# Norm tiles double-buffered, scores issued ahead of PV, and elementwise work moved to GpSimd in a diffusion block's mixer

## The chip, the cores and the metric

The kernel runs on all eight cores of one Trainium2 chip (trn2). Each core holds half of one batch element's sequence and its own copy of the weights; the cores don't talk to each other. The metric is device time in microseconds of the slowest core. The engines are TensorE (PE), VectorE (DVE), ScalarE (ACT), GpSimd (POOL) and the DMA-issuing SyncE (SP).

## The reference

Two layers over a latent stream (4 x 4096 tokens of width 1024) and a context stream (4 x 256). Every layer is FFN, mixer, FFN; every sub-layer begins with an RMSNorm whose result is scaled and shifted per channel. Cut to the mixer:

```python
def norm_modulate(x, g, shift, scale):
    return rmsnorm(x, g) * (1 + scale) + shift

def mix_latent(n, kc, vc, w_in, w_pool, pool_scale, sink, w_out, cos, sin):
    u, q, k, v = jnp.split(n @ w_in, [POOL_WIDTH, MIX_WIDTH, MIX_WIDTH + KV_WIDTH], axis=-1)
    pool_out = pool_mixer(u, w_pool, pool_scale)      # centred means over 2, 4, 8, 16 tokens, then a 128x128 map
    q = apply_rope(q.reshape(B, T, N_HEADS, HEAD_DIM), cos, sin)        # 8 heads of 64
    k = apply_rope(k.reshape(B, T, N_KV_HEADS, HEAD_DIM), cos, sin)     # 2 key/value heads
    attn_out = latent_attention(q, k, v, kc, vc, sink)   # window of 128 each side, all context keys, a sink logit
    return jnp.concatenate([pool_out, attn_out], axis=-1) @ w_out

h = h + mx[:, 5] * mix_latent(norm_modulate(h, ...), ...)    # the context stream likewise in layer 0
```

## The kernel before

**Layout.** The hidden state `hT` stays in SBUF in float32, channels on partitions (8 groups `k` of 128), 2560 token columns: 2048 of the core's own, a halo and 256 of context. Work goes by tiles of 512 columns. Some tiles cross from latent to context columns; there `colset_ranges` splits each elementwise operation in two or three.

**Order.** There is no planner: the `Sched` class appends each operation to its engine's list in program order, and each engine runs its list in order. A wait is put ahead of an operation for the last writer of what it reads and for the last writer and the readers of what it overwrites. So the place of a call in the Python text sets each engine's queue. `barrier` makes every engine wait for all.

**The norm.** `norm_mod` first calls `rstd_of`: for each `k` ScalarE squares (L344) into one of four buffers and TensorE sums over partitions with a matrix of ones into bank `pss` (L346); then ScalarE's root (L348) and VectorE's reciprocal in place (L350) give `rstd`. Then for each `k` VectorE multiplies hT by the channel's scale and by `rstd` (L364) into one of two float32 buffers `tmp_s`, and ScalarE adds the shift and writes bfloat16 (L367).

**The mixer** (`mix`) has three stages with a barrier between them, and normalises the same columns again in each, into one buffer `nTt`. P: for each tile the norm, then four blocks of eight matmuls into `pa[0]`, `pa[1]` by turns, evacuated by ScalarE (L466) and VectorE (L468) by turns; after all tiles the pooling. KV: the norm, keys and their rotated copy into `pa`, `pb` (two groups of 8 matmuls for each `g`), rope as two multiplications and an addition on VectorE (L524, L526, L528) through one pair `rt`, then values into `py` with copies on ScalarE (L536). Q, by tiles: the norm; queries in four chunks `c` of 16 matmuls with rope on VectorE (L561, L563, two L567) into `qz`; attention in items (128 queries, one `g`), each with five key blocks (two for context queries): scores into one of three banks, exponential on ScalarE (L601) into one of six `PT`, then PV into one of two banks, a reciprocal (L612) and two multiplications (L618) on VectorE; at last the output projection `wou` in eight groups `d` with residual updates on VectorE (L376). `mm` records every matmul at L111 or L113, and `dma` every transfer at L131. Layer 0 has five tiles in each stage (the fifth Q tile has 384 columns); layer 1 has five in P (the last of 128) and in KV (the last of 384), and four in Q.

Of the kernel before, what the change touches and what calls it, by code (L numbers as in the profile page):

```python
# [178 lines left out]
def build(upto="final", dump=False):  # L179
# [3 lines left out]
    with es:  # L183
# [259 lines left out]
        def mix(l):  # L443
# [67 lines left out]
            S.dma("pool", "d_w", wkv, win[l, :, :, 512:WCA], writes=[("wkv",)])  # L511
            S.op("dve", lambda e: e.memset(Vaug[:, :, :, 64:128], 1.0), writes=[("Vaug",)])
            kvcols = [(0, 512), (512, 512), (1024, 512), (1536, 512), (2048, 384) if last else (2048, 512)]
            for (c0, n) in kvcols:
# [4 lines left out]
                for g in range(2):
                    S.mm(pa[g][:, 0:n], [(wkv[:, k, g * 128:(g + 1) * 128], nTt[:, k, 0:n]) for k in range(8)],  # L520
                         reads=[("wkv",)] + nk, writes=[("pa", g)])
                    S.mm(pb[g][:, 0:n], [(wkv[:, k, 256 + g * 128:256 + (g + 1) * 128], nTt[:, k, 0:n]) for k in range(8)],
# [5 lines left out]
                    S.op("dve", lambda e, g=g, n=n, c0=c0: e.tensor_tensor(kT[:, g, c0:c0 + n], rt[0][:, 0:n], rt[1][:, 0:n], ALU.add),  # L528
                         reads=[("rt", 0), ("rt", 1)], writes=[("kT", g, c0)])
                for tb in range(n // 128):  # L530
# [18 lines left out]
            pst = [pb[0], pb[1], py[0]]  # L549
            pvb = [py[1], pmisc]  # L550
            for (c0, n) in qtiles:
                norm_mod(c0, n, 1, lambda k, o2, m: nTt[:, k, o2:o2 + m], lambda k: [("nTt", k)])
                S.dma("sp", "d_cs", cst[:, 0, 0:n], cosT[:, c0:c0 + n], writes=[("cs", 0)])
                S.dma("sp", "d_cs", cst[:, 1, 0:n], sinT[:, c0:c0 + n], writes=[("cs", 1)])
                nk = [("nTt", k) for k in range(8)]
                for c in range(4):
# [13 lines left out]
                for qb in range(n // 128):  # L570
# [12 lines left out]
                    for g in range(2):  # L583
                        pts = []
                        for (kb, mb, mbkey) in kbs:
                            si = cnt["st"] % 3
                            cnt["st"] += 1
                            stp = pst[si]
                            stkey = [("pb", 0), ("pb", 1), ("py", 0)][si]
                            pairs = []  # L590
                            rd = [("qz", 4 * g + hh) for hh in range(4)]
                            if mb is not None:
                                pairs.append((ident, mb, stp[:, :], True, False))
                                rd += [("ident",), mbkey]
                            for hh in range(4):
                                pairs.append((kT[:, g, kb * 128:(kb + 1) * 128], qz[:, 4 * g + hh, qs],
                                              stp[:, hh * 128:(hh + 1) * 128], mb is None, (mb is None) or hh == 3))
                            S.mm(stp[:, :], pairs, reads=rd, writes=[stkey])
                            pti = cnt["pt"] % NPT
                            cnt["pt"] += 1  # L600
                            S.op("act", lambda e, stp=stp, pti=pti: e.activation(PT[pti], stp[:, :], AF.Exp, scale=0.125),  # L601
                                 reads=[stkey], writes=[("PT", pti)])
                            pts.append((kb, pti))
                        pvi = cnt["pv"] % 2
                        cnt["pv"] += 1
                        pvp = pvb[pvi]
                        pvkey = [("py", 1), ("pmisc",)][pvi]
                        pairs = [(Vaug[:, kb, g, :], PT[pti]) for (kb, pti) in pts]
                        pairs.append((sinkl[0:1, :], esink[0:1, g, :]))
                        S.mm(pvp[:, :], pairs, reads=[("Vaug",), ("sinkl",), ("esink",)] + [("PT", pti) for (_, pti) in pts],  # L610
                             writes=[pvkey])
# [225 lines left out]
```

How the kernel before makes its waits and increments, by code:

```python
    def _waits(self, eng, d):  # L72
        seen = self.seen[eng]
        for s, v in d.items():
            if seen.get(s, 0) < v:
                seen[s] = v
                h = self.sems[s]
                self.ops[eng].append(lambda e, h=h, v=v: e.wait_ge(h, v))
# [10 lines left out]
    def op(self, eng, fn, reads=(), writes=()):  # L89
        self._waits(eng, self._deps(reads, writes))
        sname = "s_" + eng
        h = self.sem(sname)
        self.cnt[sname] += 1
        ev = (sname, self.cnt[sname])
        self.ops[eng].append(lambda e, fn=fn, h=h: fn(e).then_inc(h, 1))
        self.nins[eng] += 1
        self._commit(ev, reads, writes)
# [1 line left out]
    def mm(self, out, pairs, reads, writes, start=True, stop=True):  # L99
# [1 line left out]
        h = self.sem("s_pe")  # L101
        self.cnt["s_pe"] += 1
        ev = ("s_pe", self.cnt["s_pe"])
        n = len(pairs)
        for i, pr in enumerate(pairs):
            l, r = pr[0], pr[1]
            o_i = pr[2] if len(pr) > 2 else out
            st_i = pr[3] if len(pr) > 3 else (start and i == 0)
            sp_i = pr[4] if len(pr) > 4 else (stop and (i == n - 1))
            if i == n - 1:
                self.ops["pe"].append(lambda e, l=l, r=r, o_i=o_i, st_i=st_i, sp_i=sp_i: e.matmul(o_i, l, r, start=st_i, stop=sp_i).then_inc(h, 1))
            else:
                self.ops["pe"].append(lambda e, l=l, r=r, o_i=o_i, st_i=st_i, sp_i=sp_i: e.matmul(o_i, l, r, start=st_i, stop=sp_i))
        self.nins["pe"] += n
```

## Time and profile before

| | |
|---|---|
| median of 2 runs | 4055.96 us (4055.59 to 4056.34) |
| the profiled execution's own time | 4058.16 us |
| its span, core 5, the slowest | 4056.6 us (all cores 4038.8 to 4056.6) |
| TensorE's mean granted clock | 0.887 to 0.894 by core |

The profiled execution stands for the kernel: its time is 0.05% above the median. Times in the rows are us from the start of core 5's span unless marked ns. A "busy" TensorE is not TensorE at its peak; the granted clock, as a share of 2.4 GHz, says at which of its two levels (1.2 and 2.4 GHz) it ran in the mean. The name behind an arrow in square brackets is what ended the engine's idle time before that instruction.

### The profile page before, as it was taken

Reading aid. Unit: us, or ns where it says so; the run is one execution under the profiler, and the core shown is the slowest. Engines: PE = TensorE matmul, PEld = TensorE weight load, DVE = VectorE, ACT = ScalarE, POOL = GpSimd, SP = SyncE. Lnnn points to the kernel's source line nnn. Section 1 sums busy time; section 2 is a strip of 40 time slices with the busy share of each in tenths; the row PEclk is TensorE's granted clock in tenths of the full one; section 3 lists DMA queues with packets and bytes.
Section 4 is the critical chain, followed back from the end, with each engine's and each line's share of the span. In section 5 each row is a group of like instructions: output and inputs, shape, how many; then the busy total and the mean of one; then the engine's idle time right before and its main releaser. Section 6 shows DMA issues by size and latency. Waiting matters only on the chain.

```text
span 4056.6 us, 50844 instructions; the slowest of 8 cores (4038.8 to 4056.6 us)
## 1 busy us (share of the span) xinstructions
PE 3137.0 (77%) x17596; PEld 1563.3 (39%) x17596; DVE 1416.6 (35%) x1863; ACT 1075.5 (27%) x1956; POOL 215.9 (5%) x408
## 2 busy tenths in 40 slices
PE   1798999645466665998997998997554666699996
PEld 0354555322133332554553454553222333244442
DVE  0323221233456655113122223222334666513114
ACT  0313110244433333112111212111433333412112
POOL 1110000000000000110110000000000000000000
PEclk9899999866678887999998999998766888899998
DMA  8463433201210001653552232333012000143443
GB/s 183 64 113 62 79 62 60 40 1 29 42 22 6 7 3 30 110 98 65 100 96 53 49 65 46 65 68 62 1 29 54 8 6 6 21 75 63 82 72 115
DMA packets 75963, 224.19 MB, mean 55 GB/s; under 512 B 9156, under 2 KB 14532, under 8 KB 74184
## 3 DMA queue, kind: packets, MB, share of 16 engines
q0 software_dynamic: 63328, 192.24, 28.0%
q1 hardware_dynamic: 12392, 28.70, 2.2%
q8 instruction: 153, 2.51, 0.2%
q14 instruction: 90, 0.74, 0.1%
HBM read 404.74 MB, written 8.39 MB: 102 GB/s over the span
## 4 chain that ended last, share of the span: by engine, by line
PE 69%; DVE 10%; ACT 10%; issue 6%; DMA 4%; ACTq 0%; DVEq 0%; SPq 0%; POOL 0%; POOLq 0%
PE ps L113 59%; PE ps L111 10%; ACT arena L367 4%; DVE arena L350 4%; DVE arena L364 4%; ACT arena L601 3%; DVE arena L612 1%; ACT arena L344 1%; DMA arena<-wmod 1%; DMA arena<-win 1%; DMA arena<-cT 1%; DMA arena<-wab 1%; ACT arena L348 1%; ACT L348 1%; DVE arena L633 0%
## 5 line engine op out<-in xcount | busy, mean ns | idle before, releaser
L113 PE MATMUL ps<-arena 128*128 128x512 bf16 (+3 forms) x15132 | 2852.2, 334 | 682.4 <-ACT arena L367 350.3
L113 PEld LDWEIGHTS ps<-arena 128*128 128x128 bf16 x15132 | 1359.3, 101 | 1956.5 <-issue 871.7
L111 PE MATMUL ps<-arena 128*128 128x512 bf16 (+3 forms) x2464 | 820.9, 343 | 220.8 <-ACT arena L344 155.4
L415 DVE TENSOR_TENSOR arena<-arena,ps 128x512 bf16<-128x512 f32 (+2 forms) x484 | 291.8, 603 | 1151.2 <-PE ps L111 1116.1
L413 ACT ACTIVATE arena<-ps 128x512 f32<-128x512 f32 (+2 forms) x484 | 255.9, 529 | 1170.5 <-PE ps L111 1163.3
L111 PEld LDWEIGHTS ps<-arena 128*128 128x128 bf16 x2464 | 247.1, 100 | 519.9 <-issue 392.1
L376 DVE SCALAR_TENSOR_TENSOR arena<-ps,arena 128x512 f32<-128x512 f32 (+3 forms) x288 | 174.4, 620 | 617.4 <-PE ps L111 617.4
L367 ACT ACTIVATE arena<-arena 128x512 bf16<-128x512 f32 (+3 forms) x488 | 289.3, 617 | 266.6 <-DVE arena L364 260.8
L344 ACT ACTIVATE arena<-arena 128x512 bf16<-128x512 f32 (+3 forms) x440 | 220.3, 582 | 516.9 <-PE ps L111 301.0
L364 DVE SCALAR_TENSOR_TENSOR arena<-arena 128x512 f32<-128x512 f32 (+3 forms) x488 | 285.2, 620 | 70.2 <-ACT arena L367 61.1
L612 DVE RECIPROCAL arena<-ps 64x512 f32<-64x512 f32 x70 | 235.2, 3361 | 84.4 <-PE ps L111 83.9
L350 DVE RECIPROCAL arena<-arena 128x512 f32<-128x512 f32 (+3 forms) x55 | 169.2, 3076 | 268.1 <-ACT arena L348 268.1
L601 ACT ACTIVATE arena<-ps 128x512 bf16<-128x512 f32 x334 | 171.7, 606 | 165.4 <-PE ps L111 165.3
L131 POOL DMA_DIRECT2D arena<-wab x176 | 93.8, 534 | 1664.3 <-DVE arena L376 850.9
L131 POOL DMA_DIRECT2D arena<-wmod x144 | 76.7, 534 | 681.8 <-PE ps L111 668.1
L468 DVE CAST arena<-ps 128x512 bf16<-128x512 f32 (+1 forms) x36 | 24.6, 684 | 168.5 <-PE ps L111 168.5
L131 POOL DMA_DIRECT2D arena<-wo x64 | 33.9, 531 | 739.5 <-PE ps L111 739.3
L618 DVE TENSOR_TENSOR arena<-ps,arena 64x256 bf16<-64x256 f32 x140 | 58.5, 418 | 15.6 <-DVE arena L618 0.9
L413 ACT ACT_TABLE_LOAD x8 | 10.3, 1283 | 168.3 <-PE ps L111 168.3
L454 ACT ACT_TABLE_LOAD x2 | 2.6, 1283 | 193.7 <-DMA arena<-sinkrow 193.7
L601 ACT ACT_TABLE_LOAD x9 | 11.5, 1283 | 151.8 <-PE ps L111 151.8
L567 DVE TENSOR_TENSOR arena<-arena 64x512 bf16<-64x512 f32 (+1 forms) x72 | 48.4, 672 | 4.9
(31 smaller groups left out, 264.8 us busy)
## 6 DMA issues: line engine op xcount, KB each, us to landing
arena<-wab POOLq DMA_DIRECT2D x176, 512.0 KB, 5.8
arena<-wo POOLq DMA_DIRECT2D x64, 704.0 KB, 6.4
arena<-wmod POOLq DMA_DIRECT2D x144, 256.0 KB, 5.7
arena<-xT SPq DMA_DIRECT2D x8, 1280.0 KB, 24.7
outT<-arena SPq DMA_DIRECT2D x32, 256.0 KB, 2.3
arena<-cosT SPq DMA_DIRECT2D x17, 256.0 KB, 2.6
arena<-sinT SPq DMA_DIRECT2D x17, 256.0 KB, 2.9
arena<-win POOLq DMA_DIRECT2D x2, 2048.0 KB, 19.2
```

The lines of the kernel that those rows point to most:

```text
L111: self.ops["pe"].append(lambda e, l=l, r=r, o_i=o_i, st_i=st_i, sp_i=sp_i: e.matmul(o_i, l, r, start=st_i, stop=sp_i).then_inc(h, 1))
L113: self.ops["pe"].append(lambda e, l=l, r=r, o_i=o_i, st_i=st_i, sp_i=sp_i: e.matmul(o_i, l, r, start=st_i, stop=sp_i))
L131: self.ops[eng].append(lambda e: e.dma_start(out=out, in_=in_).then_inc(h, 16))
L344: S.op("act", lambda e, k=k, si=si: e.activation(sqr[si][:, 0:n], hT[:, k, c0:c0 + n], AF.Square), reads=hkeys(k, c0, n), writes=[("sq", si)])
L350: S.op("dve", lambda e: e.reciprocal(rstd[:, 0:n], rstd[:, 0:n]), reads=[("rstd",)], writes=[("rstd",)])
L364: S.op("dve", lambda e, k=k, a=a, m=m, t=t, off=off, tmp=tmp: e.scalar_tensor_tensor(tmp[:, 0:m], hT[:, k, a:a + m], Amod[:, i_norm, k, t: ...
L367: S.op("act", lambda e, k=k, m=m, t=t, off=off, tmp=tmp: e.activation(dst(k, off, m), tmp[:, 0:m], AF.Identity, bias=modraw[:, shift_i * 8 ...
L376: S.op("dve", lambda e, a=a, m=m, t=t, o2=o2: e.scalar_tensor_tensor(hT[:, d, a:a + m], pst[1][:, o2:o2 + m], gate[:, i_norm, d, t:t + 1], ...
L413: S.op("act", lambda e, pi=pi, n=n: e.activation(sa_s[pi][:, 0:n], pa[pi][:, 0:n], AF.Silu), reads=[("pa", pi)], writes=[("sa", pi)])
L415: S.op("dve", lambda e, pi=pi, n=n, j=j, off=off: e.tensor_tensor(gTb[:, j, off:off + n], sa_s[pi][:, 0:n], pb[pi][:, 0:n], ALU.mult), rea ...
L601: S.op("act", lambda e, stp=stp, pti=pti: e.activation(PT[pti], stp[:, :], AF.Exp, scale=0.125), reads=[stkey], writes=[("PT", pti)])
L612: S.op("dve", lambda e, pvp=pvp: e.reciprocal(rcp[64:128, :], pvp[64:128, :]), reads=[pvkey], writes=[("rcp",)])
```

## The change

In P and KV there are two norm buffers, `nTt` and the new `nTt2`, and `tile_norm` of the next tile is called ahead of this tile's matmuls. In Q there is one buffer still; the next tile's norm is called between attention and the output projection. Attention's items of a tile are listed first; then the first two score blocks of the next item are issued ahead of this item's PV, and the rest behind it. `PT` has eight buffers instead of six, and the reciprocal's buffer `rcp` becomes `rt[0]`. In the mixer the norm's multiplication goes to GpSimd (`eng="pool"`), as do the rope additions of keys and queries. The per-channel scale moves from the multiplication into ScalarE's shift pass, which is so for every norm, those of the FFN too, where the multiplication stays on VectorE. The semaphore names of some DMAs in the text change, which has no effect (`dma` overrides them).

```diff
-        NPT = 6
+        NPT = 8
-        rcp = alloc(F32, [512], dma=True)
+        rcp = rt[0]
+        nTt2 = A.view(MQ + 16384, BF16, [8, 512])
...
-        def norm_mod(c0, n, i_norm, dst, dst_keys):
+        def norm_mod(c0, n, i_norm, dst, dst_keys, eng="dve"):
...
-                    S.op("dve", lambda e, k=k, a=a, m=m, t=t, off=off, tmp=tmp: e.scalar_tensor_tensor(
-                        tmp[:, 0:m], hT[:, k, a:a + m], Amod[:, i_norm, k, t:t + 1], rstd[:, off:off + m], ALU.mult, ALU.mult),
+                    S.op(eng, lambda e, k=k, a=a, m=m, off=off, tmp=tmp: e.tensor_tensor(
+                        tmp[:, 0:m], hT[:, k, a:a + m], rstd[:, off:off + m], ALU.mult),
...
-                        dst(k, off, m), tmp[:, 0:m], AF.Identity, bias=modraw[:, shift_i * 8 + k, t:t + 1], scale=1.0),
+                        dst(k, off, m), tmp[:, 0:m], AF.Identity, bias=modraw[:, shift_i * 8 + k, t:t + 1],
+                        scale=Amod[:, i_norm, k, t:t + 1]),
...
+            nbuf = [nTt, nTt2]
+            def tile_norm(ti, c0, n):
+                nb = nbuf[ti % 2]
+                norm_mod(c0, n, 1, lambda k, o2, m: nb[:, k, o2:o2 + m], lambda k: [("nTt", ti % 2, k)], eng="pool")
+            tile_norm(0, *pcols[0])
+            for ti, (c0, n) in enumerate(pcols):
+                if ti + 1 < len(pcols):
+                    tile_norm(ti + 1, *pcols[ti + 1])
+                nb = nbuf[ti % 2]
...
+            tile_norm(0, *kvcols[0])
+            for ti, (c0, n) in enumerate(kvcols):
+                if ti + 1 < len(kvcols):
+                    tile_norm(ti + 1, *kvcols[ti + 1])
...
-                    S.op("dve", lambda e, g=g, n=n, c0=c0: e.tensor_tensor(kT[:, g, c0:c0 + n], rt[0][:, 0:n], rt[1][:, 0:n], ALU.add),
+                    S.op("pool", lambda e, g=g, n=n, c0=c0: e.tensor_tensor(kT[:, g, c0:c0 + n], rt[0][:, 0:n], rt[1][:, 0:n], ALU.add),
...
+            def q_norm(c0, n):
+                norm_mod(c0, n, 1, lambda k, o2, m: nTt[:, k, o2:o2 + m], lambda k: [("nTt", k)], eng="pool")
+            def emit_scores(item, sel):      # scores and exponentials of the item's key blocks kbs[sel]
...
+            def emit_pv(item):               # PV of the item, reciprocal, two multiplications
...
+            def emit_wout(c0, n):            # output projection and residual updates
...
+            q_norm(*qtiles[0])
...
-                        S.op("dve", lambda e, c=c, n=n, hf=hf, rows=rows: e.tensor_tensor(
+                        S.op("pool", lambda e, c=c, n=n, hf=hf, rows=rows: e.tensor_tensor(
                             qz[rows, 2 * c + hf, 0:n], rt[0][rows, 0:n], rt[1][rows, 0:n], ALU.add),
...
+                emit_scores(items[0], slice(0, None))
+                for ii, item in enumerate(items):
+                    if ii + 1 < len(items):
+                        emit_scores(items[ii + 1], slice(0, 2))
+                    emit_pv(item)
+                    if ii + 1 < len(items):
+                        emit_scores(items[ii + 1], slice(2, None))
+                if ti + 1 < len(qtiles):
+                    q_norm(*qtiles[ti + 1])
+                emit_wout(c0, n)
```

## Rows read from the trace of the kernel before

**Rows 1.** The page's busy time, share of the span and instructions of each engine.
```profile
PE 3137.0 (77%) x17596; PEld 1563.3 (39%) x17596; DVE 1416.6 (35%) x1863; ACT 1075.5 (27%) x1956; POOL 215.9 (5%) x408
```

**Rows 2.** The page's chain that ended last, by line.
```profile
PE ps L113 59%; PE ps L111 10%; ACT arena L367 4%; DVE arena L350 4%; DVE arena L364 4%; ACT arena L601 3%; DVE arena L612 1%; ACT arena L344 1%; DMA arena<-wmod 1%; DMA arena<-win 1%; DMA arena<-cT 1%; DMA arena<-wab 1%; ACT arena L348 1%; ACT L348 1%; DVE arena L633 0%
```

**Rows 3.** Stretches: us, busy (instructions) of PE, PEld, DVE, ACT, POOL; clock, DMA, GB/s.
```profile
760.00:881.00 121.00, 49.31 (x169) 17.54 (x170) 54.18 (x69) 62.97 (x111) 0.00 (x0) 0.68 0.11 18
...
945.20:1095.40 150.20, 74.10 (x360) 31.28 (x360) 71.59 (x92) 62.30 (x121) 0.89 (x1) 0.67 0.12 27
1095.40:1570.00 474.60, 305.62 (x1672) 141.43 (x1672) 291.12 (x297) 161.01 (x288) 4.08 (x7) 0.83 0.09 17
2816.40:2926.00 109.60, 50.79 (x173) 18.38 (x174) 45.13 (x53) 52.64 (x95) 0.00 (x0) 0.69 0.11 20
...
2974.80:3117.60 142.80, 71.89 (x352) 31.16 (x352) 66.81 (x84) 57.16 (x112) 0.90 (x1) 0.68 0.12 27
3117.60:3504.40 386.80, 257.26 (x1428) 117.62 (x1428) 241.94 (x229) 131.96 (x233) 1.42 (x2) 0.86 0.09 17
```

**Rows 4.** Timeline of one P tile: start, us, engine, line, operation [idle before].
```profile
785.53 4.26 ACT L344 ACTIVATE arena<-arena 128x512 bf16<-128x512 f32 x8
...
794.76 1.42 DVE L364 SCALAR_TENSOR_TENSOR arena<-arena 128x512 f32<-128x512 f32 x2
...
802.15 3.14 PE L113 MATMUL ps<-arena 128*128 128x512 bf16 x7 [11.73 <-ACT arena L367]
...
809.55 2.71 ACT L344 ACTIVATE arena<-arena 128x512 bf16<-128x512 f32 x5
```

**Rows 5.** The chain in order of time, KV stage: start, us, piece.
```profile
979.33 3.37 DVE arena L350
...
1064.91 3.36 DVE arena L350
```

**Rows 6.** Stretches of one Q tile, columns as in the stages' table.
```profile
1180.00:1196.40 16.40, 16.09 (x67) 6.90 (x68) 5.59 (x9) 0.00 (x0) 0.00 (x0) 0.88 0.00 1
1196.40:1212.40 16.00, 2.10 (x7) 0.48 (x5) 9.59 (x10) 9.69 (x14) 0.00 (x0) 0.65 0.00 1
1212.40:1229.20 16.80, 16.75 (x65) 7.02 (x66) 8.96 (x13) 0.00 (x0) 0.00 (x0) 0.83 0.00 0
1229.20:1275.00 45.80, 28.21 (x225) 14.72 (x223) 35.46 (x27) 23.79 (x45) 0.00 (x0) 0.98 0.04 13
```

**Rows 7.** Timeline of VectorE in attention, two items each of two tiles.
```profile
1245.48 3.36 DVE L612 RECIPROCAL arena<-ps 64x512 f32<-64x512 f32 x1 [0.65 <-PE ps L111]
...
1250.54 3.36 DVE L612 RECIPROCAL arena<-ps 64x512 f32<-64x512 f32 x1 [0.65 <-PE ps L111]
...
1530.60 3.36 DVE L612 RECIPROCAL arena<-ps 64x512 f32<-64x512 f32 x1
...
1535.11 3.36 DVE L612 RECIPROCAL arena<-ps 64x512 f32<-64x512 f32 x1
```

**Rows 8.** Groups by line and shape: count, busy us, mean ns, idle before.
```profile
L364 DVE SCALAR_TENSOR_TENSOR arena<-arena 128x512 f32<-128x512 f32 x296 | 209.5, 749 | 33.6 <-ACT arena L367 29.3 <-DVE arena L350 0.3 <-DVE arena L364 0.3
L367 ACT ACTIVATE arena<-arena 128x512 bf16<-128x512 f32 x296 | 205.0, 722 | 196.1 <-DVE arena L364 195.9 <-issue 0.2
L350 DVE RECIPROCAL arena<-arena 128x512 f32<-128x512 f32 x46 | 154.2, 3353 | 238.2 <-ACT arena L348 238.2
...
L466 ACT CAST arena<-ps 128x512 bf16<-128x512 f32 x35 | 20.5, 586 | 73.6 <-PE ps L111 73.6
...
L528 DVE TENSOR_TENSOR arena<-arena 128x512 bf16<-128x512 f32 x18 | 12.5, 692 | 1.9
...
L536 ACT CAST arena<-ps 128x128 bf16<-128x128 f32 x39 | 10.4, 266 | 108.1 <-PE ps L111 108.1
...
L180 POOL MEMSET const-float32-1.0<- 128x1 f32 x1 | 0.1, 98 | 0.0
...
L284 DVE MEMSET arena<- 128x2 f32 x1 | 0.1, 60 | 0.0
```

More of the change, by code:

```diff
@@ new lines, in emit_scores @@
+            def emit_scores(item, sel):
+                (qs, g, kbs, pts) = item
+                for (kb, mb, mbkey) in kbs[sel]:
+                    si = cnt["st"] % 3
+                    cnt["st"] += 1
+                    stp, stkey = pst[si], pstk[si]
+                    pairs = []
+                    rd = [("qz", 4 * g + hh) for hh in range(4)]
+                    if mb is not None:
+                        pairs.append((ident, mb, stp[:, :], True, False))
+                        rd += [("ident",), mbkey]
+                    for hh in range(4):
+                        pairs.append((kT[:, g, kb * 128:(kb + 1) * 128], qz[:, 4 * g + hh, qs],
+                                      stp[:, hh * 128:(hh + 1) * 128], mb is None, (mb is None) or hh == 3))
+                    S.mm(stp[:, :], pairs, reads=rd, writes=[stkey])
+                    pti = cnt["pt"] % NPT
+                    cnt["pt"] += 1
+                    S.op("act", lambda e, stp=stp, pti=pti: e.activation(PT[pti], stp[:, :], AF.Exp, scale=0.125),
+                         reads=[stkey], writes=[("PT", pti)])
+                    pts.append((kb, pti))
@@ new lines, in emit_pv @@
+            def emit_pv(item):
+                (qs, g, kbs, pts) = item
+                pvi = cnt["pv"] % 2
+                cnt["pv"] += 1
+                pvp, pvkey = pvb[pvi], pvk[pvi]
+                pairs = [(Vaug[:, kb, g, :], PT[pti]) for (kb, pti) in pts]
+                pairs.append((sinkl[0:1, :], esink[0:1, g, :]))
+                S.mm(pvp[:, :], pairs, reads=[("Vaug",), ("sinkl",), ("esink",)] + [("PT", pti) for (_, pti) in pts],
+                     writes=[pvkey])
+                S.op("dve", lambda e: e.reciprocal(rcp[64:128, :], pvp[64:128, :]), reads=[pvkey], writes=[("rt", 0)])
+                for hf in range(2):
+                    i0v = pvp[0:64, :].rearrange("p (c t q) -> p c t q", c=2, t=2)[:, :, hf, :]
+                    i1v = rcp[64:128, :].rearrange("p (c t q) -> p c t q", c=2, t=2)[:, :, hf, :]
+                    ov = aot[64 * hf:64 * hf + 64, 2 * g:2 * g + 2, qs]
+                    S.op("dve", lambda e, i0v=i0v, i1v=i1v, ov=ov: e.tensor_tensor(ov, i0v, i1v, ALU.mult),
+                         reads=[pvkey, ("rt", 0)], writes=[("aot", 2 * g), ("aot", 2 * g + 1)])
@@ L583, in mix @@
                     for g in range(2):
[L584 to L611, printed above, removed]
@@ L620, in mix @@
[L620 to L626 removed]
+                        items.append((qs, g, kbs, []))
```

63 lines of the change are left out of this document (27 added, 36 removed).

## The prediction

> **What bounds the kernel now.** I read the busy totals first [rows 1]: TensorE is busy for 77% of the span, VectorE for 35%, ScalarE for 27%, and GpSimd for 5%, nearly all of it DMA issues. The chain that ended last then says what the other 23% is [rows 2]: beside the matmul lines stand the three instructions of the norm, each about 4%: the products on VectorE (L364), the shift on ScalarE (L367), the reciprocal (L350). The table of stretches says where [rows 3]. The six rows are the three mixer stages of layer 0, then of layer 1: projection P 121 and 110 us, keys and values KV 150 and 143, queries and attention Q 475 and 387. In P and KV TensorE is busy for half of the time or less and its granted clock averages under 0.7 of full speed. Those six stretches are all that the pipelining touches, some 1,385 us.
>
> One P tile shows why [rows 4]: squares from 785.53, first product at 794.76, and TensorE starts only at 802.15 after 11.73 us idle. From the first square to that start is a chain of 16.6 us: 9.2 to the first product, then eight product and shift pairs. Nothing of the next tile begins before 809.55. KV has the same form with a longer gap [rows 5]: reciprocals 28.5 us apart ((1064.91 - 979.33) / 3), so 16.6 of chain and 11.9 of matmuls. A Q tile takes 95 us [rows 6]: output projection 16.4, then 16.0 with TensorE busy for 2.1 (the norm), query projection 16.8 at clock 0.83, attention 45.8. In attention one reciprocal starts every 5.06 us and VectorE idles 0.65 before each [rows 7]; so VectorE is all but the bound there. In layer 0's last tile, whose items mostly have two key blocks, they are 4.51 apart without a gap: one reciprocal of 3.36 and the two multiplications behind it.
>
> **The disputed price: GpSimd's elementwise work.** The eight products of each mixer norm and all rope additions go to GpSimd. The trace has no such instruction there. Below, the nearest row is the same work on VectorE, 0.69 us for an addition of 512 columns (0.75 for the product now in use); above, the slowest 512-column row is the reciprocal, 3.35 [rows 8]. A price under VectorE's is excluded by the only operation both engines do: a memset of one or two elements takes 98 ns on GpSimd and 60 on VectorE. That ratio on 0.69 gives 1.13; I take p = 1.2, with something for the hand-off, since the lower end is the same work and the upper one is not. Ends kept: 0.69 and 3.35.
>
> **P stage.** Of a tile's norm on ScalarE and GpSimd, the chain becomes 9.2 + 8p + 0.8 = 19.6 us, 3.0 more. What the prefetch hides is decided by queue order: the next tile's norm is issued ahead of this tile's matmuls, so ScalarE's evacuation of block 0 stands behind the whole next norm. TensorE does blocks 0 and 1, then block 2 waits for bank 0. After the chain come evacuation 0.59 [rows 8], block 2 cold at 3.5 (seven matmuls took 3.14 after idle [rows 4]), evacuation 0.59, hand-offs 0.3: 5.0 us until the next squares, where 7.4 stood (802.15 to 809.55). With block 2 warm it would be 3.3. So 10 chains x 3.0 - 8 gaps x 2.4 = +11 us: P gains nothing.
>
> **KV stage.** ScalarE has only four 0.27 us copies [rows 8] behind the next norm, of which two wait for a short matmul group: gap 2.5 instead of 11.9. The key matmuls run under the chain. On GpSimd the rope addition of g = 0 queues behind the next tile's eight products, and g = 1's multiplications on VectorE wait for it (one pair of rt buffers); behind those waits the next reciprocal, but that is due 9 us after the next squares, and the cosine reload on the SP queue is also due later. 10 chains x 3.0 - 8 gaps x 9.4 = -45 us. The weight DMA issued from GpSimd at the stage's start (0.9 us) ends 8 us before its first product is due.
>
> **Q stage.** The next norm is issued after attention and before the output projection. ScalarE finishes its last exponentials some two items before VectorE, so squares and root are done by VectorE's end of attention, T. The reciprocal runs to T + 3.5, products and shifts to T + 3.5 + 8p + 0.85 = T + 14.0, inside the projection's 16.4. The residual updates wait behind the reciprocal, but two banks cover that. So the 16.0 goes whole for p up to 1.5. TensorE then enters the query projection warm: 16.8 x 0.83 = 13.9.
> Rope costs back: per chunk two VectorE multiplications, then two GpSimd additions, 2 x 0.69 + 2p + 0.3 = 4.1 us, against 3.5 of matmuls. Stepping the four chunks through one pair of rt buffers ends the projection 1.3 later, at 15.2: net -1.6. The last addition ends 3.7 after that; I take it as hidden, since the first PV waits for five exponentials anyway, and uncovered it would be some 1.3 a tile, 12 us in all.
> Attention: issuing two score blocks of the next item ahead of this item's PV takes away the 0.55 above 4.51 for seven items: 45.8 to 41.9, and no more, since VectorE is then the bound. The rcp buffer, now rt[0], costs nothing: the scores wait for the same additions.
> Per later tile: -16.0 - 1.6 - 3.9 = -21.5. Six full ones -129, the short one in layer 0 -18, two first tiles -2.6 each (their norm runs while the stage's weights load, so its 3.0 more are taken as hidden; 6 us in all if not). Sum -152.
>
> **Elsewhere.** The FFN norms keep VectorE with a plain product (0.69 instead of 0.75 [rows 8]), some 0.2 us for each of the dozen norms that no matmul covers: about -3. The shift takes its scale from a pointer instead of 1.0; that is taken at 0, and with a price of up to its own 0.72 it would still be hidden behind products of 1.2 in the mixer, and cost 8 x 0.7 x 12 = 67 us at the very worst in the FFN. DMA names and two more PT buffers: 0.
>
> **Sum.** 11 - 45 - 152 - 3 = -189 on the profiled execution's 4058.2 (span 4056.6), that is 3869; it lies 0.05% above the median of the runs, 4055.96, so 3867. In p the sum moves by 160 us per microsecond for the 20 chains, some 55 for rope, and 56 more above 1.5 (seven norms that come out from under the projection).
>
> **A page that speaks against it.** For a two-input operation VectorE's row is 0.69 [rows 8] and GpSimd has none. The Trainium skill, "GPSIMD Engine Reference", section "Engine selection", advises VectorE for elementwise work on a tile and calls GpSimd about 2 times slower for two inputs; its table has 1.96 at 2,048 columns. By that, an estimate from the page, p is 1.36 and the time 3901. No run so far shows it.
>
> **Rivals.**
> Rival 1, slower: GpSimd's elementwise rate replaces the wait. In P and KV each tile then lasts 10 + 8p, with ScalarE and TensorE waiting on GpSimd. The gain is used up at p = 1.95 (215 x 0.75 + 56 x 0.45 = 187); 2% slower comes at 2.25; at 3.35 it is 215 x 2.15 + 56 x 1.85 = +566 on 3867, some 4433. For it: an in-order engine with no such row here, and 3.35 us rows exist. Against it: the memset ratio is 1.6, not 3.
> Rival 2, half VectorE's rate: twice 0.69, with products and additions both at 1.38. +0.18 x 215 = 39, so 3906. The Q norm still hides.
> Rival 3, the prefetch doesn't overlap in P and KV: TensorE's queue holds the next tile's eight square-sum matmuls ahead of this tile's own, and ScalarE's holds the evacuations behind them. If the gaps stay at 7.4 and 11.9, the 20 chains cost +60 and nothing comes back: 3867 + 19 + 75 = 3961. Against it: once their norm is there, a KV tile's 32 wide key matmuls wait only for those eight small ones.
> Rival 4, attention stays at 5.06, because score blocks ahead of PV only delay PV: 66 items less the first of each tile, 57 x 0.55 = +31, so 3898. Against it: 4.51 was reached where items are short.
>
> **How the numbers follow.** Forecast 0.58, rival 2 0.16, rival 3 0.06, rival 4 0.06, rival 1 0.14. Within 2% (about what a measurement here can tell from no change) needs p between 1.65 and 2.25, about half of rival 1. So faster by over 2% 0.86, within 2% 0.07, slower 0.07. The range starts where p is 0.69: -82 for chains and -12 for rope, 3773, so 3770; it ends at rival 3, which is p = 1.6 too, 3962. A warm block 2 (-14) lies inside.
>
> **What would show it.** GpSimd rows of 512 columns near 1.2 us; KV tiles about 22 us apart, P tiles about 24.6; reciprocals of attention 4.51 apart; no idle TensorE stretch of 13 us ahead of a query projection, and its clock above 0.83. GpSimd rows at 2 us or more would make the prediction wrong. So would a hand-off to GpSimd well over 0.1, which adds to p, or a lower clock in attention.

## The result and the profile after

The changed kernel takes 3883.4 to 3886.5 us, 4.2% less than before (ratio 0.958, 95% interval 0.9561 to 0.9599), where 3867 and -4.7% were forecast. The median over all eleven executions is 4004.46 us and that of the ten of the kernel before beside them 4213.48, because in most executions the four cores of one die took longer, in the changed kernel at a granted clock of 0.79 to 0.87 instead of 0.9; everything else here compares executions without that.

The page of the changed kernel: its span, its busy time, and its chain by line.

```profile
span 3885.0 us, 51254 instructions; the slowest of 8 cores (3871.2 to 3885.0 us)
...
PE 3113.1 (80%) x17596; PEld 1559.1 (40%) x17596; DVE 1172.0 (30%) x1491; ACT 1122.2 (29%) x1956; POOL 612.4 (16%) x780
...
PE ps L113 56%; PE ps L111 10%; DVE arena L601 5%; DVE arena L351 4%; ACT arena L368 3%; POOL arena L365 3%; DVE arena L365 1%; POOL arena L634 1%; DVE arena L606 1%; DMA arena<-wab 1%; DMA arena<-wmod 1%; ACT arena L345 1%; DMA arena<-cT 1%; ACT arena L349 1%; DVE arena L669 0%
```

Against [rows 1], GpSimd gained 396 us of work and VectorE lost 245. Against [rows 2], the products on VectorE fell from 4% of the chain to 1%, but 3% of products on GpSimd (L365) and 4% of reciprocals (L351) stand in it: part of the norm is still uncovered. The stretches say where. First the same six stages as in [rows 3], then one Q tile cut into output projection, query projection and attention (columns as there).

```profile
760.20:953.30 193.10, 92.77 (x436) 45.77 (x436) 29.88 (x25) 88.68 (x143) 51.92 (x56) 0.66 0.07 12
953.30:1083.30 130.00, 70.77 (x360) 32.70 (x360) 31.43 (x26) 67.98 (x122) 65.44 (x67) 0.72 0.13 31
1083.30:1466.80 383.50, 286.93 (x1664) 134.69 (x1664) 233.81 (x208) 160.55 (x278) 98.36 (x90) 0.90 0.09 18
2723.70:2886.00 162.30, 81.48 (x380) 40.02 (x380) 24.99 (x21) 72.85 (x120) 42.73 (x40) 0.65 0.07 13
2886.00:3006.70 120.70, 67.93 (x352) 32.44 (x352) 29.91 (x26) 61.98 (x112) 61.34 (x59) 0.71 0.14 32
3006.70:3330.90 324.20, 247.63 (x1428) 114.63 (x1428) 195.97 (x165) 136.54 (x233) 81.26 (x66) 0.90 0.10 20
1165.80:1181.40 15.60, 15.54 (x65) 6.73 (x66) 8.37 (x8) 6.51 (x8) 9.91 (x8) 0.89 0.01 2
1181.40:1197.20 15.80, 14.12 (x66) 6.11 (x65) 4.84 (x8) 0.00 (x0) 7.56 (x6) 1.00 0.00 1
1197.20:1241.60 44.40, 31.16 (x233) 16.06 (x231) 34.71 (x26) 28.19 (x51) 2.52 (x2) 0.93 0.04 13
```

The P rows here run on through the pooling to the first squares of KV (185.2 and 158.8 us before, counted in the same way). Summed over both layers, from each stage's first squares to the next stage's on the slowest core of either trace, and beside the forecast:

| stage | measured, us | forecast, us |
|---|---|---|
| P, with the pooling behind it | +11.5 (+8.0, +3.5) | +11 |
| KV | -42.0 (-20.3, -21.7) | -45 |
| Q and attention | -146.0 (-83.4, -62.6) | -152 |
| FFN | +4.8 (+2.9, +1.9) | -3 |
| sum | -171.7 | -189 |

Over all eight cores the medians of the four rows change by +8.5, -42.5, -139.3 and +3.5; in the kernel before, single cores already differ by 3.4 us in a Q stage.

In the Q tile, the 16.0 us of norm of [rows 6] have no stretch any more: ScalarE's eight shifts and GpSimd's eight products lie in the first row, beside a TensorE that is busy for 15.54 of 15.60. The query projection runs at a granted clock of 1.00, the 2.4 GHz level. The stage's mean clock rose from 0.83 and 0.86 to 0.90.

One P tile, timeline as in [rows 4]:

```profile
781.46 4.25 ACT L345 ACTIVATE arena<-arena 128x512 bf16<-128x512 f32 x8
...
787.49 3.35 DVE L351 RECIPROCAL arena<-arena 128x512 f32<-128x512 f32 x1 [16.93 <-ACT arena L349]
...
791.11 9.81 POOL L365 TENSOR_TENSOR arena<-arena 128x512 f32<-128x512 f32 x8 [10.46 <-DVE arena L351]
...
801.01 0.81 ACT L368 ACTIVATE arena<-arena 128x512 bf16<-128x512 f32 x1 [0.41 <-POOL arena L365]
801.73 0.57 ACT L468 CAST arena<-ps 128x512 bf16<-128x512 f32 x1
...
802.55 3.15 PE L113 MATMUL ps<-arena 128*128 128x512 bf16 x7 [11.81 <-ACT arena L468]
...
806.21 0.59 ACT L468 CAST arena<-ps 128x512 bf16<-128x512 f32 x1 [3.92 <-PE ps L111]
...
806.70 2.19 ACT L345 ACTIVATE arena<-arena 128x512 bf16<-128x512 f32 x4
```

TensorE idles for 11.81 us as it did for 11.73 before, but now in the middle of a tile and for an evacuation of 0.57 us (the cast L468), which stands on ScalarE behind the whole next norm. From the first squares to that cast is a chain of 20.3 us (801.73 - 781.46), and 5.0 follow to the next squares.

The reciprocals of KV (L351, first two lines) answer to [rows 5]: 23.0 us lie between one and the next ((1048.43 - 979.48) / 3). Those of attention (L601) answer to [rows 7]. Ahead of them stands the last pair of rope additions on GpSimd (L634).

```profile
979.48 3.35 DVE L351 RECIPROCAL arena<-arena 128x512 f32<-128x512 f32 x1 [16.81 <-ACT arena L349]
...
1048.43 3.35 DVE L351 RECIPROCAL arena<-arena 128x512 f32<-128x512 f32 x1 [7.16 <-ACT arena L349]
...
1198.50 2.59 POOL L634 TENSOR_TENSOR arena<-arena 64x512 bf16<-64x512 f32 x2 [1.54 <-DVE arena L630]
...
1205.31 3.36 DVE L601 RECIPROCAL arena<-ps 64x512 f32<-64x512 f32 x1 [6.95 <-PE ps L111]
...
1210.16 3.36 DVE L601 RECIPROCAL arena<-ps 64x512 f32<-64x512 f32 x1 [0.46 <-PE ps L111]
...
1214.67 3.36 DVE L601 RECIPROCAL arena<-ps 64x512 f32<-64x512 f32 x1
...
1241.64 3.35 DVE L351 RECIPROCAL arena<-arena 128x512 f32<-128x512 f32 x1
```

From the second on attention's stand 4.51 apart without a gap. The next norm's reciprocal follows at 1241.64, right behind the last item. The price that no row of before showed, in groups by form as in [rows 8]:

```profile
L365 POOL TENSOR_TENSOR arena<-arena 128x512 f32<-128x512 f32 x192 | 236.1, 1265 | 453.2 <-DVE arena L351 452.8
L368 ACT ACTIVATE arena<-arena 128x512 bf16<-128x512 f32 x296 | 235.3, 811 | 261.1 <-POOL arena L365 197.0 <-DVE arena L365 64.0
...
L634 POOL TENSOR_TENSOR arena<-arena 64x512 bf16<-64x512 f32 x64 | 80.7, 1260 | 97.5 <-DVE arena L630 95.1
L365 DVE TENSOR_TENSOR arena<-arena 128x512 f32<-128x512 f32 x104 | 70.8, 691 | 15.6 <-ACT arena L368 13.3 <-DVE arena L365 0.4
```

GpSimd takes 1.265 us where VectorE takes 0.691 for the same product, and eight in a row take 9.81, so that one starts 1.23 behind the other, the pitch. The shift on ScalarE went from 0.722 to 0.811.

### The profile page after: what moved, and what is told of

It reads as the page before. It is cut to its first block, busy times and chain, and to the rows that moved or that the text cites. A ratio compares the mean times of both kernels' runs of the same rounds, so it can differ in the third digit from the quotient of the medians.

```text
span 3885.0 us, 51254 instructions; the slowest of 8 cores (3871.2 to 3885.0 us)
## 1 busy us (share of the span) xinstructions
PE 3113.1 (80%) x17596; PEld 1559.1 (40%) x17596; DVE 1172.0 (30%) x1491; ACT 1122.2 (29%) x1956; POOL 612.4 (16%) x780
## 4 chain that ended last, share of the span: by engine, by line
PE 66%; DVE 14%; ACT 7%; issue 6%; POOL 5%; DMA 3%; DVEq 0%; ACTq 0%; SPq 0%; POOLq 0%
PE ps L113 56%; PE ps L111 10%; DVE arena L601 5%; DVE arena L351 4%; ACT arena L368 3%; POOL arena L365 3%; DVE arena L365 1%; POOL arena L634 1%; DVE arena L606 1%; DMA arena<-wab 1%; DMA arena<-wmod 1%; ACT arena L345 1%; DMA arena<-cT 1%; ACT arena L349 1%; DVE arena L669 0%
## 5 line engine op out<-in xcount | busy, mean ns | idle before, releaser
L113 PE MATMUL ps<-arena 128*128 128x512 bf16 (+3 forms) x15132 | 2822.1, 332 | 480.1 <-ACT arena L468 98.3
L113 PEld LDWEIGHTS ps<-arena 128*128 128x128 bf16 x15132 | 1356.1, 100 | 1727.4 <-issue 625.0
L111 PE MATMUL ps<-arena 128*128 128x512 bf16 (+5 forms) x2464 | 828.9, 349 | 275.3 <-ACT arena L345 218.3
L111 PEld LDWEIGHTS ps<-arena 128*128 128x128 bf16 (+1 forms) x2464 | 246.9, 101 | 581.6 <-issue 453.5
L368 ACT ACTIVATE arena<-arena 128x512 bf16<-128x512 f32 (+3 forms) x488 | 336.6, 708 | 333.9 <-POOL arena L365 232.0
L365 POOL TENSOR_TENSOR arena<-arena 128x512 f32<-128x512 f32 (+2 forms) x280 | 283.2, 1041 | 554.0 <-DVE arena L351 537.5
L378 DVE SCALAR_TENSOR_TENSOR arena<-ps,arena 128x512 f32<-128x512 f32 (+3 forms) x288 | 174.0, 618 | 594.0 <-PE ps L111 594.0
L345 ACT ACTIVATE arena<-arena 128x512 bf16<-128x512 f32 (+3 forms) x440 | 220.2, 580 | 388.5 <-DVE arena L378 221.6
L351 DVE RECIPROCAL arena<-arena 128x512 f32<-128x512 f32 (+3 forms) x55 | 169.2, 3076 | 283.2 <-ACT arena L349 283.0
L601 DVE RECIPROCAL arena<-ps 64x512 f32<-64x512 f32 x70 | 235.2, 3360 | 62.5 <-PE ps L111 56.3
L365 DVE TENSOR_TENSOR arena<-arena 128x512 f32<-128x512 f32 (+3 forms) x208 | 109.9, 537 | 40.7 <-ACT arena L368 34.5
L634 POOL TENSOR_TENSOR arena<-arena 64x512 bf16<-64x512 f32 (+1 forms) x72 | 88.6, 1230 | 106.5 <-DVE arena L630 103.8
L628 DVE TENSOR_TENSOR arena<-ps,arena 128x512 f32<-128x512 f32 (+1 forms) x36 | 24.4, 677 | 113.2 <-POOL arena L634 76.0
```

The source lines that it names most:

```text
L111: self.ops["pe"].append(lambda e, l=l, r=r, o_i=o_i, st_i=st_i, sp_i=sp_i: e.matmul(o_i, l, r, start=st_i, stop=sp_i).then_inc(h, 1))
L113: self.ops["pe"].append(lambda e, l=l, r=r, o_i=o_i, st_i=st_i, sp_i=sp_i: e.matmul(o_i, l, r, start=st_i, stop=sp_i))
L345: S.op("act", lambda e, k=k, si=si: e.activation(sqr[si][:, 0:n], hT[:, k, c0:c0 + n], AF.Square), reads=hkeys(k, c0, n), writes=[("sq", si)])
L351: S.op("dve", lambda e: e.reciprocal(rstd[:, 0:n], rstd[:, 0:n]), reads=[("rstd",)], writes=[("rstd",)])
L365: S.op(eng, lambda e, k=k, a=a, m=m, off=off, tmp=tmp: e.tensor_tensor(tmp[:, 0:m], hT[:, k, a:a + m], rstd[:, off:off + m], ALU.mult), re ...
L378: S.op("dve", lambda e, a=a, m=m, t=t, o2=o2: e.scalar_tensor_tensor(hT[:, d, a:a + m], pst[1][:, o2:o2 + m], gate[:, i_norm, d, t:t + 1], ...
```

## The experiments

Two theories stood after the result. The first is the prediction's: the norm's place in the in-order queues and GpSimd's price per product make up the time. The rival: the price alone counts, and any cheaper engine gains by its rate. Two more questions came along: whether each prefetch pays by itself, and where 17 us of the forecast stayed. All kernels but the last, and the one that adds an edit to the split, are the changed kernel with one edit. Two times are single executions and have no interval, as marked.

**All norm products back on VectorE.**

```diff
-norm_mod(..., lambda k: [("nTt", ti % 2, k)], eng="pool")   # P, KV
+norm_mod(..., lambda k: [("nTt", ti % 2, k)], eng="dve")
-norm_mod(..., lambda k: [("nTt", k)], eng="pool")           # Q
+norm_mod(..., lambda k: [("nTt", k)], eng="dve")
```

> The changed kernel (3885 us) with the products of every mixer norm on VectorE again; rope additions stay on GpSimd. Queue theory (each engine's list in order, with its prices): in P and KV the chain of a norm falls from 20.3 to about 16.9 us, 20 x 3.4 = 68 us less; in Q the eight products stand on VectorE ahead of the residual updates, so the output projection stops after two groups until they are through, some 5.5 us in each of 7 transitions, 38 us more. Together 3855, with Q tiles about 80 us apart instead of 74.8. Rival, price alone: VectorE has idle time there and its product is cheaper, so Q stays at 74.8 and the time is 3817.

It took 3864 to 3870 us, 0.9533 (0.9516 to 0.955) of before. P tiles came to 21.6 us and KV tiles to 19.3, but Q tiles went from 75.0 to 81.9 ((1380.55 - 1134.82) / 3). Its timeline during an output projection:

```profile
1138.27 1.29 DVE L365 TENSOR_TENSOR arena<-arena 128x512 f32<-128x512 f32 x2
...
1144.70 1.40 DVE L378 SCALAR_TENSOR_TENSOR arena<-ps,arena 128x512 f32<-128x512 f32 x2
...
1145.70 1.87 PE L113 MATMUL ps<-arena 128*128 128x512 bf16 x4 [5.47 <-DVE arena L378]
```

The products are nearly half as long and the tile is 7 us longer: the residual update (L378) that frees a bank of PSUM, the memory into which matmuls write, stands behind the reciprocal and eight products, and TensorE stops for 5.47. Queue place decides here, not the rate. The price-alone rival fell.

**Products on VectorE in P and KV alone** (first pair of lines above).

> The changed kernel with the products on VectorE in P and KV only, on GpSimd in Q. Queue theory: 68 us less, 3817; P tiles about 22 us apart instead of 25.2, KV tiles 19.6 instead of 23.0, Q as in the changed kernel. Rival, ScalarE's shift (0.81 us) already bounds the chain: less than 15 us, 3870 or more.

One execution: 3821.4 us, 62 to 65 less than the changed kernel. P 21.5 and KV 19.2 us a tile, Q 75.3. So GpSimd is the right engine in Q, where a matmul stretch covers it, and the wrong one in P and KV, where the norm chain sets the tile: there 20 chains cost some 3 us each.

**Rope additions back on VectorE.**

```diff
-S.op("pool", ... kT[:, g, c0:c0 + n], rt[0][:, 0:n], rt[1][:, 0:n], ALU.add
+S.op("dve", ... kT[:, g, c0:c0 + n], rt[0][:, 0:n], rt[1][:, 0:n], ALU.add
-S.op("pool", ... qz[rows, 2 * c + hf, 0:n], rt[0][rows, 0:n], rt[1][rows, 0:n], ALU.add
+S.op("dve", ... qz[rows, 2 * c + hf, 0:n], rt[0][rows, 0:n], rt[1][rows, 0:n], ALU.add
```

> The changed kernel with the rope additions on VectorE again; norm products stay on GpSimd. Queue theory: the query projection ends 0.5 to 1 us earlier and the first reciprocal of attention follows 6 instead of 7 to 8 us behind it, 2 to 3 us in each of 9 Q tiles, KV unchanged: some 22 us less, 3863. Rival, VectorE is the bound of Q and 1.4 us more for each of four chunks costs what GpSimd's wait cost: 3885, no change.

3869 to 3872 us, 0.954 (0.9523 to 0.9557). Q tiles are 72.5 us ((1313.10 - 1168.06) / 2), 2.5 less. From the norm's reciprocal to attention's first it is 36.9 us (1204.92 - 1168.06) where it was 39.6 (1205.31 - 1165.75): 1.0 of that lies in the query projection, and 1.7 behind it, where attention's first reciprocal now follows after 6.4 us (1204.92 - 1198.51) instead of 8.1. The second part is the rope that the prediction took as hidden. The total fell by less than the expected 22 us because KV tiles grew by a microsecond, from 23.0 to 24.0, which nothing in the queues explains. Their timeline:

```profile
1009.62 10.73 POOL L365 TENSOR_TENSOR arena<-arena 128x512 f32<-128x512 f32 x8 [13.14 <-DVE arena L351]
...
1010.60 0.84 DVE L542 TENSOR_TENSOR arena<-arena 128x512 bf16<-128x512 f32 x1
```

GpSimd's eight products take 10.73 instead of 9.82 in the changed kernel's KV tile when VectorE's additions fall among them, and the addition shown takes 0.84 instead of 0.69. That led to the split below.

**Attention's items in turn.**

```diff
-emit_scores(items[0], slice(0, None))
-for ii, item in enumerate(items):
-    if ii + 1 < len(items):
-        emit_scores(items[ii + 1], slice(0, 2))
+for item in items:
+    emit_scores(item, slice(0, None))
     emit_pv(item)
-    if ii + 1 < len(items):
-        emit_scores(items[ii + 1], slice(2, None))
```

> The changed kernel with attention's items in turn again: all score blocks of an item, then its PV; all else stays. Theory of the prediction: reciprocals go from 4.51 back to 5.06 us apart, 57 x 0.55 = 31 us more, 3916. Rival (the prediction's fourth): issuing scores ahead bought nothing and the 4.51 comes from elsewhere: 3885, reciprocals stay at 4.51.

One execution: 3915.1 us, some 30 more. Its VectorE timeline shows the 0.65 of [rows 7] again:

```profile
1223.68 3.36 DVE L601 RECIPROCAL arena<-ps 64x512 f32<-64x512 f32 x1 [0.65 <-PE ps L111]
...
1228.74 3.36 DVE L601 RECIPROCAL arena<-ps 64x512 f32<-64x512 f32 x1 [0.65 <-PE ps L111]
```

So the score blocks ahead of PV are what brought 5.06 to 4.51, and leaving them out costs what rival 4 priced, +31.

**No prefetch in P and KV** (all else kept), **no prefetch in Q.**

```diff
-tile_norm(0, *pcols[0])
 for ti, (c0, n) in enumerate(pcols):      # and so for kvcols
-    if ti + 1 < len(pcols):
-        tile_norm(ti + 1, *pcols[ti + 1])
+    tile_norm(ti, c0, n)
```

> The changed kernel (3885 us) with each tile's own norm ahead of its matmuls in P and KV, as before the change; products stay on GpSimd, two buffers stay. Queue theory: the gap between a norm's end and the next squares goes back from about 5 to 7.4 in P and from 2.5 to 11.9 in KV: 8 x 2.4 + 8 x 9.4 = 94 us more, 3979. Rival (the prediction's third): the prefetch hid nothing there: 3885.

```diff
+emit_wout(c0, n)
 if ti + 1 < len(qtiles):
     q_norm(*qtiles[ti + 1])
-emit_wout(c0, n)
```

> The changed kernel with the next Q tile's norm called behind the output projection instead of ahead of it; all else stays. Theory of the prediction: the norm comes out from under the projection, 16.0 plus 3.7 for GpSimd's products, and the query projection starts cold again, 2 to 3 more: 7 x 22 = 154 us more, 4039; Q tiles 97 apart instead of 74.8. Rival, the gain in Q comes from attention and from the scale's new place: less than 40 us more.

The first took 3988 to 3993 us (0.9837, 0.9808 to 0.9865), the second 4047 to 4056 (0.9986, 0.997 to 1.0002). Each shows TensorE's wait for the last shift, in the timelines of a P tile and of a Q tile:

```profile
811.02 3.07 PE L113 MATMUL ps<-arena 128*128 128x512 bf16 x7 [15.42 <-ACT arena L368]
```

```profile
1303.12 3.15 PE L113 MATMUL ps<-arena 128*128 128x512 bf16 x7 [16.84 <-ACT arena L368]
```

The prefetch is worth some 105 us in P and KV, and some 165 in Q: without the Q prefetch all other edits together come out at no change that can be told.

**The scale back in the product, where VectorE makes it (FFN).**

```diff
+if eng == "dve":
+    S.op("dve", ... e.scalar_tensor_tensor(tmp[:, 0:m], hT[:, k, a:a + m],
+        Amod[:, i_norm, k, t:t + 1], rstd[:, off:off + m], ALU.mult, ALU.mult) ...)
+    S.op("act", ... AF.Identity, bias=modraw[:, shift_i * 8 + k, t:t + 1], scale=1.0) ...)
+    continue
```

> The changed kernel with the per-channel scale back in VectorE's product wherever that product is on VectorE, that is in the FFN norms only, with a plain shift on ScalarE behind it (0.72 us in place of 0.81); the mixer stays. Theory: the FFN stretches give back the 5 us that they lost, 3880. Rival, those 5 us are scatter of the weights' transfers from run to run: 3885 and stretches that differ by less than 2 us.

3879.8 to 3880.3 us (0.9564, 0.9523 to 0.9605): by the total no more than a hint. One FFN norm of 512 columns tells more. Its first squares and its last shifts, in the kernel before, the changed kernel and this one:

```profile
1580.14 4.25 ACT L344 ACTIVATE arena<-arena 128x512 bf16<-128x512 f32 x8
...
1595.42 1.38 ACT L367 ACTIVATE arena<-arena 128x512 bf16<-128x512 f32 x2 [0.28 <-DVE arena L364]
```

```profile
1484.68 4.25 ACT L345 ACTIVATE arena<-arena 128x512 bf16<-128x512 f32 x8
...
1500.00 1.52 ACT L368 ACTIVATE arena<-arena 128x512 bf16<-128x512 f32 x2 [0.18 <-DVE arena L365]
```

```profile
1484.86 4.25 ACT L345 ACTIVATE arena<-arena 128x512 bf16<-128x512 f32 x8
...
1500.14 1.38 ACT L369 ACTIVATE arena<-arena 128x512 bf16<-128x512 f32 x2 [0.29 <-DVE arena L366]
```

It lasts 16.66, 16.84 and 16.66 us, so the pointer costs 0.18 a norm and putting the scale back returns it. The two whole FFN stretches are 1254.2 us (1466.99 to 2721.22) and 552.1 (3326.58 to the end) here, against 1256.9 and 554.1 in the changed kernel and 1254.0 and 552.2 before; but they can't carry the finding. In the changed kernel the first one differs from core to core between 1252.3 (1458.67 to 2710.97, core 0) and 1257.7 (1461.25 to 2718.93, core 2), and the combined kernel at the end, whose FFN has the plain shift too, has 1255.7 (1394.54 to 2650.28, core 7) and 553.1. The groups of this run have both shifts side by side, the pointer scale at L376 and the plain one at L369:

```profile
L376 ACT ACTIVATE arena<-arena 128x512 bf16<-128x512 f32 x192 | 156.1, 813 | 198.9 <-POOL arena L373 198.7
...
L369 ACT ACTIVATE arena<-arena 128x512 bf16<-128x512 f32 x104 | 72.0, 722 | 68.8 <-DVE arena L366 68.8
```

**P and KV products by turns on VectorE and GpSimd.**

```diff
-S.op(eng, lambda e, ...: e.tensor_tensor(tmp[:, 0:m], hT[:, k, a:a + m], rstd[...], ALU.mult)
+S.op("dve" if eng == "split" and k % 2 == 0 else ("pool" if eng == "split" else eng), ...)
...
-norm_mod(..., lambda k: [("nTt", ti % 2, k)], eng="pool")   # P, KV
+norm_mod(..., lambda k: [("nTt", ti % 2, k)], eng="split")
```

> The changed kernel with the products of P and KV by turns on VectorE (even k) and GpSimd (odd k), all on GpSimd in Q. Queue theory: both run beside each other, ScalarE's shift of 0.81 us sets the pitch, and the chain falls to about 16.7 us: 3813, VectorE's product stays at 0.69. Rival, the two engines exclude one another when both read two SBUF operands (the Trainium skill, SBUF - State Buffer, calls the port they share an exclusive lock): a pair takes 1.26 + 0.69 and the pitch is 0.98, the chain 18.0: 3839, and VectorE's product rows lengthen to 1 us or more.

3859 to 3860 us (0.9513, 0.949 to 0.9536), above both expectations. Its timeline in a P tile:

```profile
811.10 0.69 DVE L365 TENSOR_TENSOR arena<-arena 128x512 f32<-128x512 f32 x1
811.26 1.65 POOL L365 TENSOR_TENSOR arena<-arena 128x512 f32<-128x512 f32 x1 [15.64 <-DVE arena L351]
...
813.97 1.27 POOL L365 TENSOR_TENSOR arena<-arena 128x512 f32<-128x512 f32 x1 [1.05 <-ACT arena L368]
814.63 1.15 DVE L365 TENSOR_TENSOR arena<-arena 128x512 f32<-128x512 f32 x1 [1.13 <-ACT arena L368]
```

Whichever product starts second lasts longer: GpSimd's 1.65 behind a VectorE product of 0.69, VectorE's 1.15 behind a GpSimd product of 1.27. Each such row holds most of what was left of the first one's (0.39 of 0.53, 0.46 of 0.61), and then its own time. The Trainium skill, "SBUF — State Buffer", section "Who interferes with whom", states that a VectorE instruction with two SBUF inputs shuts out a GpSimd instruction that reads SBUF, and the other way round; these rows agree, though 0.14 and 0.15 us of the overlap were not waited for.

**The same with VectorE's second operand in PSUM.**

```diff
+if eng == "split":
+    S.op("dve", lambda e: e.tensor_copy(pmisc[:, 0:n], rstd[:, 0:n]), ...)
-    tmp[:, 0:m], hT[:, k, a:a + m], rstd[:, off:off + m], ALU.mult),
+    tmp[:, 0:m], hT[:, k, a:a + m], (pmisc if eng == "split" and k % 2 == 0 else rstd)[:, off:off + m], ALU.mult),
```

> The run with products by turns on VectorE and GpSimd (3859 us), where VectorE's products took 1.15 us beside GpSimd's, with VectorE reading rstd from a PSUM bank (one copy of 0.4 to 0.7 us more in each norm), so that it has one SBUF operand. If the two exclude one another over the second SBUF operand: VectorE's products go back to 0.69 us. The time still doesn't fall, because each engine has one buffer and GpSimd's 1.26 plus the shift's 0.81 plus hand-offs of 0.24 is the 2.31 us of a pair already: 3859 to 3871. Rival, any SBUF operand collides: 1.15 stays. Rival, the exclusion alone set the pair's 2.31: it falls to 1.7 and the time to 3820.

3868 to 3874 us (0.9539, 0.9521 to 0.9557). Groups by form:

```profile
L367 POOL TENSOR_TENSOR arena<-arena 128x512 f32<-128x512 f32 x128 | 160.0, 1268 | 515.3 <-DVE arena L351 275.3 <-DVE ps L357 189.0 <-ACT arena L370 50.6
...
L367 DVE TENSOR_TENSOR arena<-arena,ps 128x512 f32<-128x512 f32 x64 | 44.0, 688 | 56.0 <-ACT arena L370 54.2 <-DVE ps L357 0.3
```

Both rates are back at 1.27 and 0.69, so it was the second SBUF operand that shut the engines out. The time didn't fall, as expected: with two tmp buffers in turn, GpSimd always has the same one, and a pair lasts as long as its product, the shift and the hand-offs (1.27 + 0.81 + 0.2) whatever VectorE does. GpSimd's products start 2.32 us apart here (822.49, 824.81) and 2.31 in the run before (813.97, 816.28); the 0.69 copy comes on top. That a further buffer would shorten the pair was not run.

**P's evacuations all on VectorE.**

```diff
-evac(utok[:, blk, :], pa[pi][:, :], [("pa", pi)], [("utok", blk)])
+S.op("dve", lambda e, pi=pi, blk=blk: e.tensor_copy(utok[:, blk, :], pa[pi][:, :]), ...)
```

> The changed kernel (3885 us) with one edit in P: all four blocks of a tile are evacuated by VectorE, none by ScalarE. Queue theory: nothing stands behind the next norm in ScalarE's list, the gap of 5 us goes, P tiles 20.3 instead of 25.2 us apart: 8 x 4.9 = 39 less, 3846. Rival (as the prediction's third), TensorE's own list holds P up, with the next tile's square sums ahead of this tile's blocks: 3885.

3846 to 3853 us (0.9488, 0.9473 to 0.9503). P tiles are 20.3 us, the bare chain, where 25.2 stood. The idle TensorE ahead of block 2 is gone; what is left lies ahead of the squares:

```profile
799.19 4.32 PE L111 MATMUL ps<-arena 128*128 128x512 bf16 x8 [7.36 <-ACT arena L345]
```

**Put together.** Products of P and KV on VectorE, with the scale in them and a plain shift there and in the FFN; Q's on GpSimd with the pointer; rope on VectorE; in P, blocks 0 and 1 and their evacuations issued between the next norm's reciprocal and its products, blocks 2 and 3 evacuated by VectorE behind them.

```diff
             S.op("dve", ... e.reciprocal(rstd ...))
+            if mid:
+                mid()                     # P: blocks 0, 1 of this tile, evacuated by ScalarE
...
+                    S.op("dve", ...)      # blocks 2, 3
```

> A version that should beat both kernels: products of P and KV on VectorE with the scale in them and a plain shift, on GpSimd in Q; rope additions on VectorE; in P blocks 0 and 1 of a tile and their evacuations on ScalarE stand between the next norm's reciprocal and its products, blocks 2 and 3 are evacuated by VectorE behind them. Queue theory, from the runs so far: 3820 of the run with the products moved, less 22 for rope in Q (GpSimd idle in KV now, so nothing is lost there), 36 for P (its tiles 17.5 instead of 22 us apart), 8 for the scale: 3754. Rival, the P stage is bound by TensorE's cold blocks and not by what stands in ScalarE's list: 3790.

3748 to 3755 us, 0.9248 (0.9235 to 0.9261) of before: faster than both kernels. P tiles are 16.5 us, KV about 19, Q 72.5. Its timeline in P:

```profile
799.65 0.58 ACT L496 CAST arena<-ps 128x512 bf16<-128x512 f32 x1 [1.86 <-PE ps L111]
...
801.38 0.58 ACT L496 CAST arena<-ps 128x512 bf16<-128x512 f32 x1 [1.14 <-PE ps L111]
...
807.70 1.28 DVE L498 CAST arena<-ps 128x512 bf16<-128x512 f32 x2
...
808.50 4.25 ACT L345 ACTIVATE arena<-arena 128x512 bf16<-128x512 f32 x8
```

The evacuations now fall into ScalarE's wait for the reciprocal, where they cost nothing.

## Where the prediction held and which of its steps failed, point by point

**The total.** The step that failed is the base of the sum: "it lies 0.05% above the median of the runs, 4055.96, so 3867". Two executions, 0.02% apart, stood for the median; over the ten beside the changed kernel's it is 4213.48, and the changed kernel's 4004.46 lies 42 us above the end of the range, 3962. Nothing in the two times showed that, and its cause stays open. Against the 3883.4 to 3886.5 of the result, inside the range, the forecast is 16 to 20 us (0.4 to 0.5%) low. Of the 17.3 in the table of stages, 7.8 lie in the FFN, 6 in Q, 3 in KV and 0.5 in P.

**The price of GpSimd.** p = 1.2 was taken, 1.265 a product and 1.23 a pitch were measured. Rival 2 (twice VectorE's row, 3906) is too high: the ratio is 1.83, or 1.78 by the pitch. Rival 1's 1.95 us is far off. By the page "GPSIMD Engine Reference" of the Trainium skill, section "Engine selection" (about 2 times, 1.96 in its table), the estimate was p = 1.36 and 3901; these runs show less.

**P.** Right by mechanism: the evacuation behind the next norm, block 2 cold, a gap of 5.0. The chain is 20.3 where 19.6 was forecast. The pitch makes 0.2 of it, 0.2 is the hand-off from the reciprocal to GpSimd (791.11 - 790.84 = 0.27, where VectorE's own product followed 0.11 behind it, 794.76 - 794.65), and 0.3 lies ahead of the root (786.70 - 781.46 = 5.2, before 790.51 - 785.53 = 5.0). That P gains nothing, and why, is shown by moving the evacuations alone (-4.9 a tile).

**KV.** Right: 23.0 a tile for "about 22", by the same longer chain. Rival 3 is refuted: gaps of 2.7 (23.0 - 20.3) and 5.0 stand in place of 11.9 and 7.4, and taking the prefetch out costs 105 us.

**Q.** The norm goes whole, as forecast: the last shift ends 14.4 us after the last item (1255.23 + 0.81 - 1241.64; 14.0 forecast), inside a projection of 15.6. The query projection is 15.8 for a forecast 15.2. Attention is 44.4 instead of 41.9, the mis-sized term: "I take it as hidden, since the first PV waits for five exponentials anyway". The first reciprocal comes 8.1 us after the projection (1205.31 - 1197.20), where it was 6.25 (1235.45 before, 1229.20 in [rows 6]): 1.9 a tile against "uncovered it would be some 1.3 a tile". Rope on VectorE, which takes 2.5 off a tile, 1.7 of them here, confirms the place. A further 0.3 is attention's first interval, 4.85 and not 4.51; the rest was not traced. Rival 4 did not come.

**FFN.** "That is taken at 0" was the other mis-sized step, and it turns the sign. The pointer scale adds 0.09 to each shift, more than the plain product saves (0.75 to 0.69), so a norm of 512 columns costs 0.18 more; on the dozen norms that the prediction counts that is an estimated 2 us of cost where 3 of gain were forecast. The Trainium skill, "ScalarE: Activation LUTs", section "What ACT_TABLE_LOAD costs", gives some 93 ns for each operand read through a pointer; the rows here agree, with 89 (811 - 722). The rest of the measured +4.8 is not shown to be the pointer's, since the stretches scatter by as much from core to core.

**Not settled.** What the 0.3 us ahead of the root are. The stage's granted clock rose in Q (0.83 and 0.86 to 0.90), but no run separates that from the idle time that went. The two further `PT` buffers and `rcp` in `rt[0]`, both forecast at 0, were not undone by themselves.

## What to carry to other kernels

When a stage is prefetched in program order, list what stands behind it on each in-order engine: a 0.6 us evacuation behind a 20 us norm cost 5 us a tile, and a slower engine that leaves the evacuating queue free can beat a faster one that blocks it. Move work to GpSimd where a long matmul stretch covers it (the Q norm), and keep it off where the elementwise chain sets the tile (P, KV). Count an added step's latency at the consumer that waits first: the last rope addition delayed attention by 2 us in the tile shown.

## What the runs showed of the hardware

A two-input GpSimd operation of 512 columns takes 1.26 us for 128 and for 64 partitions, with f32 and with bf16 output (1.265 and 1.260 in the groups; VectorE's product takes 0.69). ScalarE's pass over 128x512 costs 0.81 us with scale and bias from pointers, 0.72 with the scale a constant. VectorE and GpSimd shut each other out when both read two operands from SBUF (0.69 to 1.15, 1.27 to 1.65), and not when one of VectorE's lies in PSUM.
